# VectorE's order of the weight sums, low parts and additions in a seven-product MLP, changed

### What is the reference?

```python
def sq_relu_mlp(h, w1, w2):
    return jnp.square(jax.nn.relu(h @ w1)) @ w2

x = x + gt2[..., None, :] * sq_relu_mlp(modulate(rms_norm_2(x, norm2), sh2, sc2), w_mlp1, w_mlp2)
```

### What was edited?

VectorE's program in the second product is put in another order, and the table of the order of sums follows it. The first half of t3 takes the place before the first low part at n == 6 (there t2's first half stood behind it); both halves of t2 and the second half of t3 come together after the first low part of step 1; the additions of a step stand between the two low parts of the next; both halves of t4 come in step 2. t2's own wait for `second_loaded1` goes, as t3 has waited for it. Instructions and their sizes stay.

```diff
--- before.py
+++ after.py
@@ -156,9 +156,9 @@
 
     order = []
     for k in range(PAIRS):
-        order += [("s3", k)] + [("t1", u) for u in range(2) if k == 2] + [("t2", 0) for _ in range(k == 3)]
+        order += [("s3", k)] + [("t1", u) for u in range(2) if k == 2] + [("t3", 0) for _ in range(k == 3)]
         order += [("s1", k), ("s2", k), ("s4", k)]
-    return order + [("t2", 1), ("t3", 0), ("t3", 1), ("t4", 0), ("t4", 1)]
+    return order + [("t2", 0), ("t2", 1), ("t3", 1), ("t4", 0), ("t4", 1)]
 
 
 SUM_AT = {what: n + 1 for n, what in enumerate(_sum_order())}
@@ -3490,7 +3490,6 @@
             def sum_t2(i, u):
 
                 dve.wait_ge(sem("sevenths_low"), 2 * i * SEVEN + u + 1)
-                dve.wait_ge(sem("second_loaded1"), 64 * (i + 1))
                 dve.wait_ge(sem("sums_ready"), summed(i, "t1", u))
                 sum_of(half_of(second[:, 0], u), half_of(second[:, 3], u), half_of(t1, u), ALU.subtract)
 
@@ -3515,12 +3514,7 @@
                 else:
                     dve.wait_ge(unit_done, unit("mlp", 0, i * MLP_PER + DC + 2 * step + 1) + 1 + CREDIT)
 
-            def add(i, step):
-
-                for p in range(2):
-                    add_tile(i, step, p)
-
-            def add_tile(i, step, p):
+            def add(i, step, p):
 
                 t, cols = tile_of(step, p)
                 src = bank(BANKS_OF_STEP[step][p])
@@ -3549,7 +3543,6 @@
                         ins_.then_inc(sem("out_copied"), 1)
 
             last = MLP_BLOCKS - 1
-            base = last * 2 * SEVEN
             for i in range(MLP_BLOCKS):
                 for n in range(DC):
                     hidden(i, n)
@@ -3562,43 +3555,36 @@
                         sum_t1(i, 0)
                         sum_t1(i, 1)
                     if n == 6:
+                        sum_t3(i, 0)
                         low_of(i, 0, 0)
-                        sum_t2(i, 0)
                 low_of(i, 0, 1)
                 hidden_low(i, PAIRS - 1)
                 low_of(i, 1, 0)
+                sum_t2(i, 0)
                 sum_t2(i, 1)
-                low_of(i, 1, 1)
-                add(i, 0)
-                low_of(i, 2, 0)
-                sum_t3(i, 0)
-                low_of(i, 2, 1)
                 sum_t3(i, 1)
-                add(i, 1)
-                low_of(i, 3, 0)
-                add(i, 2)
-                low_of(i, 3, 1)
-                sum_t4(i, 0)
-                if i == last:
-                    gated_rows(1, base + 2 * 1 + 1)
-                low_of(i, 4, 0)
-                add(i, 3)
-                low_of(i, 4, 1)
-                sum_t4(i, 1)
-                if i == last:
-                    gated_rows(SEVEN - 1, base - 1)
-                low_of(i, 5, 0)
-                add(i, 4)
-                low_of(i, 5, 1)
-                if i == last:
-                    gated_rows(4, base + 2 * 4 + 1)
-                low_of(i, 6, 0)
-                add(i, 5)
-                low_of(i, 6, 1)
-                if i == last:
-                    gated_rows(5, base + 2 * 5 + 1)
+                for step in range(1, SEVEN):
+                    if step > 1:
+                        low_of(i, step, 0)
+                    add(i, step - 1, 0)
+                    add(i, step - 1, 1)
+                    low_of(i, step, 1)
+                    if step == 2:
+                        sum_t4(i, 0)
+                        sum_t4(i, 1)
+                    if i == last:
+                        base = last * 2 * SEVEN
+                        if step == 3:
+                            gated_rows(1, base + 2 * 1 + 1)
+                        if step == 4:
+                            gated_rows(SEVEN - 1, base - 1)
+                        if step == 5:
+                            gated_rows(4, base + 2 * 4 + 1)
+                        if step == 6:
+                            gated_rows(5, base + 2 * 5 + 1)
                 if i < last:
-                    add(i, SEVEN - 1)
+                    for p in range(2):
+                        add(i, SEVEN - 1, p)
             for p in range(2):
                 t, cols = tile_of(SEVEN - 1, p)
                 bank_ready(last, SEVEN - 1, p)
```

### Where does the old version spend its time?

How to read it: one execution, slowest core, us unless ns; L and a number is a source line. 1 busy time by engine, 2 the same in 40 slices (tenths; PEclk the granted TensorE clock), 3 DMA queues, 4 the chain that set the end, 5 groups by cost and what they waited for, 6 DMA issues and landing times.

```text
span 1718.8 us, 24102 instructions
## 1 busy us (share of the span) xinstructions
PE 1671.9 (97%) x8633; PEld 1362.4 (79%) x8633; DVE 1177.6 (69%) x1778; ACT 883.4 (51%) x1512; POOL 611.0 (36%) x667
## 2 busy tenths in 40 slices
PE   8999999989999999999999999999999999999998
PEld 6877778767786667878888888888888878888886
DVE  5578685587557864466658848867733389687779
ACT  4465565786366654356552344565533344444442
POOL 2644444435542106311114432333244640605140
PEclk9999999999999999999999999999999999999999
DMA  7452633332321002211138621121133251505041
GB/s 223 115 184 78 184 95 112 96 99 74 82 85 52 26 13 80 58 38 26 38 99 279 222 62 37 38 61 51 50 86 99 86 173 37 172 24 183 27 145 49
DMA packets 217154, 160.60 MB, mean 93 GB/s; under 512 B 8333, under 2 KB 190614, under 8 KB 217046
## 3 DMA queue, kind: packets, MB, share of 16 engines
q1 hardware_dynamic: 201758, 125.50, 25.1%
q10 hardware_dynamic: 15288, 33.66, 5.8%
HBM read 156.98 MB, written 2.16 MB: 93 GB/s over the span
## 4 chain that ended last, share of the span: by engine, by line
PE 67%; DVE 10%; issue 10%; ACT 7%; POOL 5%; DMA 1%; ACTq 0%; DVEq 0%; POOLq 0%; SPq 0%
PE ps L758 15%; PE ps L762 15%; PE ps L759 15%; POOL wl L701 5%; PE ps L3330 2%; PE ps L3326 2%; PE ps L3327 2%; PE ps L2345 2%; DVE mod_late L2741 2%; PE ps L2327 2%; PE ps L1780 1%; PE ps L2334 1%; PE ps L2891 1%; ACT wh L721 1%; PE ps L1748 1%
## 5 line engine op out<-in xcount | busy, mean ns | idle before, releaser
L701 POOL TENSOR_TENSOR wl<-raw,wh 128x256 fp32r<-128x256 f32 (+1 forms) x647 | 587.4, 938 | 1006.8 <-ACT wh L721 1006.7
L758 PE MATMUL ps<-ah,wh 128*128 128x512 f32 (+1 forms) x1144 | 456.9, 399 | 5.4 <-DVE al L886 2.2
L762 PE MATMUL ps<-ah,wl 128*128 128x512 f32 (+1 forms) x1144 | 446.8, 391 | 0.3
L759 PE MATMUL ps<-al,wh 128*128 128x512 f32 (+1 forms) x1144 | 445.7, 390 | 0.0
L721 ACT ACTIVATE wh<-raw 128x1024 fp32r<-128x1024 f32 (+1 forms) x188 | 197.0, 1049 | 185.0 <-PE ps L762 144.1
L758 PEld LDWEIGHTS ps<-ah,wh 128*128 128x128 f32 (+1 forms) x1144 | 213.6, 187 | 58.7 <-issue 6.8
L762 PEld LDWEIGHTS ps<-ah,wl 128*128 128x128 f32 (+1 forms) x1144 | 213.4, 187 | 49.6 <-POOL wl L701 2.3
L759 PEld LDWEIGHTS ps<-al,wh 128*128 128x128 f32 (+1 forms) x1144 | 213.8, 187 | 43.7 <-issue 1.7
L758 PE MATMUL ps<-bh,wh 128*128 128x512 f32 (+1 forms) x332 | 133.8, 403 | 1.7 <-DVE bl L1586 1.6
L762 PE MATMUL ps<-bh,wl 128*128 128x512 f32 (+1 forms) x332 | 130.5, 393 | 0.8 <-POOL wl L701 0.7
L759 PE MATMUL ps<-bl,wh 128*128 128x512 f32 (+1 forms) x332 | 129.8, 391 | 0.0
(11 more groups left out here) (486 smaller groups left out, 3109.0 us busy)
## 6 DMA issues: line engine op xcount, KB each, us to landing
raw<-w_in SPq DMA_DIRECT2D x52, 512.0 KB, 3.8
raw<-ssm_w_in SPq DMA_DIRECT2D x40, 512.0 KB, 4.0
ada_late<-w_ada ACTq DMA_DIRECT2D x16, 1024.0 KB, 6.6
raw<-w_mlp SPq DMA_DIRECT2D x32, 512.0 KB, 4.3
second<-w_mlp SPq DMA_DIRECT2D x32, 512.0 KB, 5.3
ada_raw<-w_ada ACTq DMA_DIRECT2D x16, 512.0 KB, 4.6
cum_rows<-cum_saved ACTq DMA_DIRECT2D x16, 512.0 KB, 4.0
raw<-ssm_w_out SPq DMA_DIRECT2D x16, 512.0 KB, 3.4
```

What stands on the lines that cost most here:

```text
L701: nc.gpsimd.tensor_tensor(wl[:, s, part], raw[:, s, part], wh[:, s, part].bitcast(F32), ALU.subtract).then_inc(lo_ready, LOW_PIECES * (par ...
L758: nc.tensor.matmul(dst, w_hi[k], x_hi[k], start=k == 0, stop=False)
L759: nc.tensor.matmul(dst, w_hi[k], x_lo[k], start=False, stop=False)
L762: ins = nc.tensor.matmul(dst, w_lo[k], x_hi[k], start=False, stop=k == n - 1)
```

### How fast was the old version?

| | |
|---|---|
| time, median of 3 | 1720.65 us (1720.63 to 1722.1) |
| profiled execution, its own time | 1720.65 us |
| its span | 1718.8 us |
| TensorE busy | 1671.9 us, 97% |
| VectorE busy | 1177.6 us, 69% |
| ScalarE busy | 883.4 us, 51% |
| GpSimd busy | 611.0 us, 36% |
| mean granted clock | 0.998 |

### What happened to the run time?

Run time went up by 0.79%.

The changed kernel took 1734.94 us (median of four runs, 1734.56 to 1735.34) against 1721.38 us for the kernel before beside it: ratio 1.0079, interval 1.0061 to 1.0096. It is 13.6 us slower. The direction was forecast, but the time lies above the forecast range of 1726.0 to 1731.5 us.

A forecast was written before the change was run, and what follows sets the result against it. The prediction took TensorE to bound the first three blocks of the MLP's second product and VectorE the fourth; 2.7 us in each of three blocks, 8.0 us in all, added to 1720.65 gave 1728.7 us, range 1726.0 to 1731.5.

The forecast's parts named there:

- The lateness of the low part: Step 1, second half, MLP's second product: low part starts 3.5 us later, ends 2.7 us after TensorE wanted it.
- the third sum brought ahead of step 0: Before step 0: replaces a sum of equal length, moves the first low part by only 1.2 us, within its slack.
- the way to no loss that the prediction named: Low part under 1 us late, fourth block about 2 us shorter: about 1719 us; chances faster 0.03, the same 0.05.
- The price of a stand: First three blocks: TensorE's new wait goes straight into the time, 2.7 us each, 8.0 us in all.
- The fourth block: VectorE is the limit, same work back to back: counted as nothing, perhaps 0.3 us of new VectorE idle time.
- One late item or several: First three blocks: only step 1's second-half low part matters; from step 2 on each low part is ready before its matmuls.

### Why the change is slower, and where the prediction was right and wrong

**The main cause.** The new order puts three of VectorE's weight sums in a row, 1.14 us each, and the two additions of step 0 ahead of a low part that stood behind one sum and had 0.8 us in hand. That low part is 3.5 us later, and the late results cost 13.0 us in the MLP, of 13.6 us measured. In the changed kernel TensorE stands 2.73 us in each of the MLP's four blocks for the low part of step 1's second half; in the first three, where TensorE is the limit, that goes into the time, with a granted clock of 0.50 (half clock) on top in two of them. With all the sums taken apart again, and only the exchange of t3's and t2's first halves kept, the kernel took 1723.0 us against 1721.4 us for the kernel before, no difference clear of the scatter, and 0.5 us more in the MLP; with only two further sums and step 0's additions moved ahead of that low part in the kernel before, the first three blocks lost 4.5, 4.5 and 2.9 us, as in the changed kernel (4.5, 4.2 and 2.9).

**The lateness of the low part: right.** The prediction had it 3.5 us later than before and 2.7 us after TensorE wanted it. The trace shows 3.47 and 2.73 us. That the third sum brought ahead of step 0 would cost nothing was right too: in the changed kernel TensorE waited for no low part of step 0. The resulting direction was right as well, and the way to no loss that the prediction named (a delay under 1 us and a fourth block shortened by about 2 us) did not come.

**The price of a stand: too low, the first term that missed.** The prediction took 2.7 us of standing to cost 2.7 us per block, 8.0 us in all. It cost 4.47, 4.20 and 2.88 us, 11.55 us. Of each, 0.13 us is a gap behind the first late matmuls. The rest of the excess in the first two is the clock: the granted clock went to 0.50 of full speed, 1.2 GHz, for 3.4 us as TensorE started again, and its matmuls were then 0.43 us apart instead of 0.23. That cost 1.6 and 1.35 us; in the second block 0.6 us of the half clock fell into the stand itself. In the third block, after a stand just as long, the clock stayed full. When the same stand was filled with small matmuls of a constant, no half clock appeared in the MLP and all three blocks lost 2.86 us, 8.6 us in all: this is what the prediction's term would have been had the clock held. The time was 6.2 us above the one forecast: 3.55 us are this term, 1.43 us the fourth block, and the other 1.3 us lie outside the MLP's own account (0.7 us between the kernel before's 1720.65 us, from which the prediction added up, and its 1721.38 us beside the changed kernel; 0.6 us between 13.56 us in the medians and 12.98 us in the MLP). The Trainium skill, "TensorE: Matmul & The Clock Gate", Part 1, has the clock at two levels, 1.2 and 2.4 GHz, chosen by how busy the array has been; the trace agrees on the two levels, with a granted clock of 0.50 and 1.00. The same section puts matmuls of 512 columns 426.7 ns apart at the lower level, which agrees with the 0.43 us seen, and 215.7 ns at the upper, where this trace has 227 ns for float32r with new weights each time; the measurement decides.

**The fourth block: counted as nothing, cost 1.43 us.** The prediction reasoned that VectorE is the limit there and does the same work back to back, with perhaps 0.3 us of new idle time. The work is nearly the same (VectorE busy 43.95 us before and 44.25 us after, in the 49 us from the block's last `relu`), but it was no longer back to back: after TensorE's stand and slow restart VectorE stood 0.7 us for high parts that ScalarE could not yet write, as their slot was still being read, and 0.3 us for TensorE's results, where before it had no such wait. With the stand filled, so that the restart was at full clock, that block lost only 0.21 us. In another order VectorE can starve without half clock: with the low part in question 2.3 us later in the kernel before, it stood 1.3 us for one high part there, and the block lost 1.42 us. A limiting engine's share of busy time was right; that it would stay supplied was not checked closely enough.

**One late item or several: incomplete.** The prediction said that the low part was the one that matters, and that everything from step 2 on would be ready. That held in the changed kernel, but only because TensorE was already late. With the low part alone put back in its place the kernel still took 1728.0 us, 6.1 us above the kernel before: TensorE's wait read 1.71 us in each block, at the first matmul of step 2, for the additions of step 0. With these put back too it took 1726.5 us, and its wait read 0.98 us, for the low part of step 2, in each of the first three blocks. What has to be moved is the run of sums, not the thing that waits behind it.

**What was not the change.** 1.17 us of the difference between the two profiled spans arose before the MLP, in code that is the same; over eight profiled kernels with that code the same point came between 1426.4 and 1430.5 us. Half clock of 3.4 us at a time occurs there too, once in the profile of the kernel before and twice in that of the changed one; how much of the 1.17 us it makes is not shown. Terms of a microsecond should be read between two points inside the changed stage, where the first three blocks of the kernel before took 81.60 us each.

**Left open.** Why three of four equal stands in the changed kernel came with half clock and the third one did not. The kernel before with that low part alone made late showed the same pattern, three of four with the third one spared. Each kernel's pattern comes from one profiled run. Stands whose waits read 1.7 us or less (in three kernels, up to four each) were never followed by it in the MLP. The runs do not show what decides in between.

### What carries over to other kernels?

When work is reordered on an engine that is nearly full, write down for each result when its reader wants it, and move nothing longer than its slack ahead of it; here two further sums and two additions, 3.5 us, met 0.8 us. Price a new stand of TensorE like this one (2.7 us) above its length: here half clock came with most of them, at up to 1.6 us more each, and in the fourth block the slow restart kept VectorE waiting for high parts. After undoing what the waits name, look again: the next item behind the same block of work may be late too, and the name in the profile may be that of a neighbour (here a high part that had been finished 3 us earlier) instead of the semaphore that came last.

### What did the runs show of the hardware?

- A wait of TensorE that read 2.56 us (2.73 us lost by start times) came with a granted clock of 0.50 for 3.4 us in six of eight cases over two kernels. In the four of these where TensorE was the limit it cost a further 1.35 to 1.6 us. The clock fell between 0.6 us before TensorE started again and 0.8 us after it. Waits of 1.71, 1.43 and 0.98 us were followed by none in the MLP.
- 22 records of small matmuls over 2.62 us in the same gap kept the granted clock at 1.00 in the one profiled run, with the product thrown away.
- The idle time shown beside a matmul is 0.16 us less than what was lost, since the row of 0.39 us overlaps the next start at 0.23 us. A matmul that comes up to 0.16 us late shows no wait at all. After a wait for the low part, a further 0.13 us went before the next group (1.03 to 1.04 us from the first of the four late matmuls to the next group at full clock, where it is 0.91 us otherwise).
